# Transposes of the scan interleaved behind one wait, and the output stage's loads issued by ScalarE

### Which function is being tuned?

```python
def step(S, inp):
    w_t, k_t, v_t, kk_t, a_t = inp[:5]
    s_kk = jnp.einsum('nbhvk,nbhk->nbhv', S, kk_t)
    S = S * w_t[..., None, :] - s_kk[..., :, None] * (kk_t * a_t)[..., None, :] + v_t[..., :, None] * k_t[..., None, :]
    y_t = jnp.einsum('nbhvk,nbhk->nbhv', S, inp[5]) if emit else None
    return S, y_t

def rwkv7_output(y, r, k_dir, v, z, r_k, ln_gain, ln_bias, w_out):
    yh = split_heads(y)
    mean = jnp.mean(yh, axis=-1, keepdims=True)
    var = jnp.mean(jnp.square(yh - mean), axis=-1, keepdims=True)
    yn = ((yh - mean) * lax.rsqrt(var + RWKV_LN_EPS)).reshape(y.shape) * ln_gain + ln_bias
    bonus = jnp.sum(split_heads(r)[None] * split_heads(k_dir) * r_k, axis=-1, keepdims=True) * split_heads(v)[None]
    out = (yn + jnp.sum(bonus, axis=0).reshape(y.shape)).astype(z.dtype)
    return (out * jax.nn.silu(z)) @ w_out
```

### What was edited?

In `chosen_dve` the wait for the product "Q" of the step before stands ahead of all four transposes, and the transposes alternate between the two destinations. The event `(s, "out")` is still given at the fourth. In the output stage the 16 loads of `bon` and `z` and the two of the residual are issued by ScalarE: the 16 ahead of its first activation, the residual's within its loop, after groups 3 and 7. SyncE issues only the four slabs, with no wait between them but for the slots.

```diff
@@ chosen_dve
-    rows = b.T16 if n == 0 else b.Q16
+    rows, other = (b.T16, b.Q16) if n == 0 else (b.Q16, b.T16)
     e.wait_ge(*S_.act_blocks.at(s, "S"))
-    for dst in (b.Q16, b.T16):
-        if s and dst is b.T16:
-            e.wait_ge(*S_.inverse_made.at(s - 1, 1, "Q"))
-        for k in range(2):
-            x = b.turned[:, 512 * k:512 * k + 512]
-            if dst is rows:
-                e.transpose(dst.rearrange("p h (b k m) -> p b m h k", b=2, k=2)[:, k],
-                            x.rearrange("p (f m) -> p m f", m=16)).then_inc(*solved.next())
-            else:
-                e.transpose(dst.rearrange("p h (b k i) -> p b i h k", b=2, k=2)[:, k],
-                            x.rearrange("p (k i m) -> p i k m", k=2, i=16)).then_inc(*solved.next())
-    S_.blocks_solved.values[s, "out"] = S_.blocks_solved.n
+    if s:
+        e.wait_ge(*S_.inverse_made.at(s - 1, 1, "Q"))
+    for k in range(2):
+        x = b.turned[:, 512 * k:512 * k + 512]
+        e.transpose(rows.rearrange("p h (b k m) -> p b m h k", b=2, k=2)[:, k],
+                    x.rearrange("p (f m) -> p m f", m=16)).then_inc(*solved.next())
+        e.transpose(other.rearrange("p h (b k i) -> p b i h k", b=2, k=2)[:, k],
+                    x.rearrange("p (k i m) -> p i k m", k=2, i=16)).then_inc(
+            *solved.next((s, "out")) if k else solved.next())
     yield
@@ output_sp
-    S_, b = pl.S, pl.outp
-    loads, res = (S_.bz0, S_.bz1, S_.bz2, S_.bz3), pl.G["res"].rearrange("k p n -> p k n")
-    for k in range(8):
-        e.dma_start(b.bo[:, k, :], pl.G["bon"][k]).then_inc(*loads[k // 2].next())
-        e.dma_start(b.zz[:, k, :], pl.G["z"][k]).then_inc(*loads[k // 2].next(*(["in"] if k % 2 else [])))
-        if k == 0:
-            slab_load(pl, e, ("rw_out", 0), pl.ins["rw_out"][0])
-    slab_load(pl, e, ("rw_out", 1), pl.ins["rw_out"][1])
-    e.wait_ge(*S_.centred.at(3, 1))
-    e.dma_start(pl.R[:, 0:4, :], res[:, 0:4, :]).then_inc(*S_.res_in.next("in"))
-    slab_load(pl, e, ("rw_out", 2), pl.ins["rw_out"][2])
-    e.wait_ge(*S_.centred.at(7, 1))
-    e.dma_start(pl.R[:, 4:8, :], res[:, 4:8, :]).then_inc(*S_.res_in1.next("in"))
-    slab_load(pl, e, ("rw_out", 3), pl.ins["rw_out"][3])
+    for m in range(4):
+        slab_load(pl, e, ("rw_out", m), pl.ins["rw_out"][m])
@@ output_act
-    S_, b = pl.S, pl.outp
+    S_, b, Y = pl.S, pl.outp, pl.R
+    loads = (S_.bz0, S_.bz1, S_.bz2, S_.bz3)
     for event in ends(pl, "scan"):
         e.wait_ge(*event)
+    for k in range(8):
+        e.dma_start(b.bo[:, k, :], pl.G["bon"][k]).then_inc(*loads[k // 2].next())
+        e.dma_start(b.zz[:, k, :], pl.G["z"][k]).then_inc(*loads[k // 2].next(*(["in"] if k % 2 else [])))
...
         if s:
             root(s - 1)
+        if s in (3, 7):
+            part = slice(s - 3, s + 1)
+            e.dma_start(Y[:, part, :], pl.G["res"].rearrange("k p n -> p k n")[:, part, :]).then_inc(
+                *(S_.res_in if s == 3 else S_.res_in1).next("in"))
```

### What does the profiler show before the change?

The page is one execution under the profiler, slowest core; times in us unless marked ns, Lnnn a source line. Parts: engine busy times, 40 slices in busy tenths (PEclk is TensorE's granted clock), DMA queues, the critical chain, the costliest instruction groups (busy, mean ns, idle before and its releaser), DMA issues.

```text
span 5335.2 us, 63185 instructions
## 1 busy us (share of the span) xinstructions
PE 4952.2 (93%) x27502; PEld 2753.1 (52%) x27502; DVE 1480.8 (28%) x2779; ACT 1074.7 (20%) x2066; POOL 323.9 (6%) x302
## 2 busy tenths in 40 slices
PE   7878999987899999999998978988899999989999
PEld 3444444444444444665454557877544555544444
DVE  1272120227222010110324146665311344410100
ACT  1121000012200012110214123433211333311210
POOL 0110000011000000000014100000000011000000
PEclk9879999987999999999999989999999999989999
DMA  3232212213212211111134222121311000101211
GB/s 114 84 123 78 79 67 75 73 72 126 87 71 74 71 53 63 49 52 41 63 128 134 102 84 72 52 71 28 119 54 53 22 26 27 41 25 70 87 71 55
DMA packets 91874, 378.39 MB, mean 71 GB/s; under 512 B 8144, under 2 KB 33744, under 8 KB 62160
## 3 DMA queue, kind: packets, MB, share of 16 engines
q1 hardware_dynamic: 78048, 327.44, 17.2%
q0 software_dynamic: 9808, 37.75, 2.1%
q10 hardware_dynamic: 3744, 9.14, 0.5%
HBM read 334.46 MB, written 39.85 MB: 70 GB/s over the span
## 4 chain that ended last, share of the span: by engine, by line
PE 69%; DVE 4%; ACT 2%; issue 2%; DMA 0%; POOL 0%; POOLq 0%; DVEq 0%; ACTq 0%; SPq 0%
PE ps L521 29%; PE ps L333 20%; PE ps L542 5%; PE ps L3265 2%; PE ps L1720 1%; PE ps L3192 1%; PE ps L339 1%; PE ps L3276 1%; PE ps L2370 1%; PE ps L3195 1%; PE ps L3191 1%; PE ps L921 1%; PE ps L3193 1%; PE ps L2320 0%; PE ps L1751 0%
## 5 line engine op out<-in xcount | busy, mean ns | idle before, releaser
L521 PE MATMUL ps<-A,W 128*128 128x512 f32 (+1 forms) x5408 | 2167.3, 561 | 23.4 <-DVE A L1643 6.2
L521 PEld LDWEIGHTS ps<-A,W 128*128 128x128 f32 x5408 | 1028.1, 191 | 1119.6 <-issue 1076.8
L333 PE MATMUL ps<-A,W 128*128 128x512 f32 (+3 forms) x2368 | 665.1, 445 | 13.7 <-DMA W<-in_rw_in 6.0
L333 PE MATMUL ps<-A 64*64 64x64 f32 (+3 forms) x8416 | 511.1, 242 | 114.1 <-ACT A L3418 23.1
L333 PEld LDWEIGHTS ps<-A 64*64 64x64 f32 (+2 forms) x8416 | 471.0, 153 | 223.5 <-issue 142.3
L333 PEld LDWEIGHTS ps<-A,W 128*128 128x128 f32 (+2 forms) x2368 | 352.9, 174 | 303.9 <-issue 273.3
L542 PE MATMUL ps<-W,A 128*128 128x512 f32 (+1 forms) x896 | 366.1, 572 | 1.8 <-ACT A L1507 1.8
L542 PEld LDWEIGHTS ps<-W,A 128*128 128x128 f32 x896 | 173.2, 194 | 192.9 <-issue 186.5
L435 ACT ACTIVATE A<-R 128x512 f32<-128x512 f32 (+1 forms) x96 | 52.6, 574 | 779.7 <-DVE R L1517 354.9
L1637 DVE SCALAR_TENSOR_TENSOR A<-ps,V,A 128x512 f32<-128x512 f32 (+1 forms) x48 | 31.0, 661 | 486.9 <-PE ps L333 486.3
L1517 DVE SCALAR_TENSOR_TENSOR R<-ps,MOD,R 128x512 f32<-128x512 f32 (+1 forms) x48 | 31.7, 662 | 439.8 <-PE ps L521 438.5
(11 more groups left out here) (353 smaller groups left out, 4238.1 us busy)
## 6 DMA issues: line engine op xcount, KB each, us to landing
W<-in_ada SPq DMA_DIRECT2D x48, 1024.0 KB, 5.4
W<-in_w_up SPq DMA_DIRECT2D x44, 1024.0 KB, 4.8
W<-in_w_down SPq DMA_DIRECT2D x32, 704.0 KB, 4.0
W<-in_w_in SPq DMA_DIRECT2D x18, 1024.0 KB, 4.8
W<-in_sgu_v SPq DMA_DIRECT2D x16, 1024.0 KB, 4.8
W<-in_sgu_u SPq DMA_DIRECT2D x16, 1024.0 KB, 4.7
W<-in_sgu_z SPq DMA_DIRECT2D x16, 1024.0 KB, 4.8
W<-in_sgu_o SPq DMA_DIRECT2D x16, 1024.0 KB, 4.8
```

Source lines behind the costliest of these rows:

```text
L333: r = e.matmul(out, a, b, start=start and i == 0, stop=stop and i == len(pairs) - 1, skip_group_check=loose)
L521: t = e.matmul(ps, w[:, k, c:c + mc], x(k, seg), start=k == 0, stop=k == kt - 1)
```

### How fast was the old version?

| | |
|---|---|
| median of three runs | 5342.55 us |
| profiled execution | 5337.04 us, span 5335.2 us |
| granted TensorE clock, mean | 0.955 |
| TensorE busy | 4952.2 us, 93% |
| VectorE busy | 1480.8 us, 28% |
| ScalarE busy | 1074.7 us, 20% |
| scan and its lead-in, 3126 to 3770 us | TensorE 558.77 us busy, VectorE 385.72 us, ScalarE 234.39 us; clock 0.94 |
| head of the output stage, 3770 to 3800 us | TensorE 23.07 us busy, ScalarE 11.30 us; DMA share 0.96, 366 GB/s |
| the first 18 loads of the program, from ScalarE's queue | issues of `in_xT` take 453/516/2877 ns (min/median/max), the last starts at 19.0 us |

### Faster or slower?

Change in run time: +0.89%.

The changed kernel took 5392.24 us (median of five runs, 5370.88 to 5400.62) against 5341.03 us before (median of five, 5337.04 to 5347.6). The ratio is 1.0089, 95% interval 1.0065 to 1.0113, which is 35 to 60 us. The profiled execution took 5381.13 us with a span of 5379.3 us, 44.1 us more than the span of before, at a mean granted clock of 0.949 (0.955 before).

What follows compares the result with a forecast made beforehand. The prediction took TensorE to set the pace in both stages, waiting for VectorE in the scan and ScalarE in the output stage. 19.5 + 11 = 30.5 us gave 5373 us, between 5358 and 5386.

Steps and rivals of the forecast that it cites:

- the output stage's term: Head of the output stage: 16 issues by ScalarE move its first activation from 3771.06 to about 3781 us, taken as +11 us.
- the sum's silence: Whole kernel: the sum held only 19.5 us for the scan and 11 us for the output stage, 30.5 us together.
- Which work of the scan is delayed: Scan, VectorE: the first pair of transposes (2.05 us) moves behind product "Q", and all that follows comes about 2 us later.
- ten times 1.95 = 19.5 us: Scan: the wait occurs 11 times, ten in steps with affected transposes; TensorE loses 1.95 us in each, 19.5 us.
- such moments: Scan, VectorE: idle time of up to 0.5 us in some steps, to be taken off the delay of about 2 us.
- The place of the wait: Scan: TensorE, idle 1.97 us until VectorE's output addition releases it, was to idle longer by VectorE's delay.
- both signs of this: Output stage: issues may be held up as in the program's first loads (18 in about 19 us), with 4 MB of slabs simultaneous.
- the shorter figure: Output stage: the 16 issues, filling the queue from 3769.9 to 3780.9 us before, put the first activation at about 3781 us.
- The upper bound, 5386 us: Whole kernel: upper end of the forecast range, 5358 to 5386 us around 5373 us; slower given 0.93.

### Why the prediction had the direction right and the size too small

The main cause of the slowdown is that both edits put work of another engine ahead of an instruction that TensorE waits for. In the output stage ScalarE issues 16 loads before its first activation: the stage grew from 58.3 to 75.1 us, and the edit alone made the kernel 1.0052 times as long (1.0033 to 1.0070). In the scan VectorE's wait for a product stands ahead of four transposes and not of two: the scan grew from 577.1 to 593.9 us in the mean of six and four traces, and the edit alone made the kernel 1.0055 times as long (1.0035 to 1.0075). What failed in the prediction is the output stage's term, 11 us where 16.8 us were measured, and the sum's silence on what lies behind that stage, where 6.7 us were added.

**Which work of the scan is delayed: right.** The prediction said that the first pair of transposes, made until then while TensorE was still on the product, would move behind it and delay what follows on VectorE by about 1.95 us a step: the masked copies, which take TensorE's results out of PSUM, and the additions to the state and the output. The copies began 1.8 us after VectorE's release by the product before and 3.6 us after it in the changed kernel, 1.84 us later. With only the wait moved, and the transposes in their old order, TensorE had the same new wait for the copies (15.4 us in the scan), and the kernel took 1.0042 times as long (1.0015 to 1.0069).

**What TensorE loses by it: right in kind, somewhat too large.** The prediction took ten times 1.95 = 19.5 us, at the wait for the output addition. The loss is read from VectorE's release by the product to TensorE's first block of products behind the output addition. This took 6.5 to 7.1 us a step before and 8.35 to 8.39 us in the changed kernel, over the ten such parts of the scan 67.2 and 83.8 us: 16.6 us more. In all traces the ten parts came to 66.1 to 67.7 us with the scan as before and to 83.6 to 83.9 us with the wait ahead, 16.8 us more in the mean, which is all that the scan grew by in the mean. Of the 2.9 us that the prediction took too much, 0.9 us is time that VectorE already stood idle between the copies in two steps (0.38 and 0.49 us); the prediction named such moments and did not subtract them. The rest is that the pair delays what follows by 1.84 us or less, and not by its full 1.95 us. The place of the wait was off too: TensorE now stops first at its decay sums, the matmuls between the product and the output addition, for 1.99 us.

In the profiled pair TensorE's idle time in the scan grew by only 10.2 us, and 9.8 us came as busy time at a lower granted clock (0.92 instead of 0.94). That does not halve the cost of the wait. In one step the decay sums took 3.45 us and the wait behind them was 0.49 us; in the next they took 1.97 us and the wait was 1.97 us; the length from VectorE's release on was 8.38 and 8.37 us. Work that runs slowly while another engine's chain sets the pace takes the place of idle time.

**The clock: left out of the sum.** In the kernel before, about half of the scan steps have one stretch of about 4 us near or at 1.2 GHz, which begins about 1 to 2 us behind the 1.97 us of idle time; some have one of 7 to 18 us. In the changed kernel such stretches are 7 to 12 us long in most steps from the fourth on, and 92 us of the scan pass at 1.2 GHz instead of 65 (each microsecond counted by how far its granted clock lies below full speed, half speed being all of it). Two stretches of the changed kernel and one of the kernel before show the two lengths (clock is the third number from the end):

```profile
3378.00:3389.00 11.00, 9.80 (x104) 8.63 (x104) 3.53 (x7) 1.74 (x4) 0.00 (x0) 0.54 0.66 190
```

```profile
3273.00:3277.00 4.00, 3.45 (x8) 2.53 (x8) 3.94 (x7) 0.96 (x3) 0.00 (x0) 0.57 0.94 321
```

```profile
3272.80:3276.80 4.00, 4.00 (x69) 4.00 (x68) 0.00 (x0) 0.00 (x0) 0.00 (x0) 0.57 1.09 269
```

The first two are of the changed kernel, the third of the kernel before. Outside the ten parts named above the scan took 506.8 us before and 510.3 us in the changed kernel: 3.4 us of the profiled pair's difference. These lengths vary for unaltered code too: the kernel before had between 65 and 92 us at 1.2 GHz in its scan over four traces, at an idle time of 65.6 to 66.7 us. The Trainium skill, TensorE: Matmul & The Clock Gate, Part 1, says that the clock gate judges activity in windows that run on freely and do not start anew with the kernel, so that one kernel meets them differently from run to run. The traces agree, with 508.2 to 519.2 us of TensorE time for the same work in the unedited kernel's scan. With the wait ahead, busy time was 519.1 us in the mean of four traces against 511.7 us in the mean of six, but the rest of the scan, outside those ten parts, was 510.2 us in the mean either way. So the traces show no cost of the clock in the scan beyond its spread, and they do not show which gap, placed where, lengthens a slow stretch.

**The output stage: right mechanism, term too small.** The prediction moved ScalarE's first activation from 3771.06 us to about 3781 us, behind the 16 issues, and took 11 us. The issues took 16.0 us, not 10 to 11; the activation came 16.2 us behind the end of the scan instead of 1.3 us, and the stage grew by 16.8 us (TensorE 14.5 us more idle and 2.3 us more busy, at a granted clock of 0.82 instead of 0.94). Ten loads went out at half a microsecond each, and the next two held ScalarE for 4.27 and 2.94 us. The prediction named both signs of this, the program's first 18 loads in about 19 us and the 4 MB of slabs at the same moment, and still took the shorter figure. Two of those first issues had taken 4.47 and 2.88 us, also beside 4 MB on SyncE's queue. With the slabs held back until ScalarE had begun, no issue took more than 0.98 us, all took 8.7 us, and the stage was 68.5 us, 10.1 us longer than before: the 11 us fit that kernel, not this one. The Trainium skill, DMA: Bandwidth & Descriptors, Queues, rings and completion order, says that each DMA engine takes turns between the queues that have work for it; the trace agrees, as the loads of `z` landed after 14.9 us (median) beside the slabs on the other queue and after 8.1 us without them.

**What lies behind: missing.** The profiled execution had 6.7 us more behind the output stage, in code that no edit touches; nothing in the sum allowed for that. One later trace of the unedited kernel had 7.1 us more there too, so it can come without any edit. But the other three of its four traces were short there and all seven traces of edited kernels long, and each half timed alone also lies above what its own part explains (1.0052 is 28 us against 17 in the output stage, 1.0055 is 29 us against 17 in the scan). How much of these 6.7 us the change brings about, and by what, stays open.

**The sum and the range.** 30.5 us were forecast, and 51 us measured by the medians (35 to 60 by the interval). The profiled pair differs by 44.1 us: 16.6 us by the delay in the scan, 3.4 us in the rest of the scan, 0.6 us ahead of it, 16.8 us in the output stage and 6.7 us behind. That the scan's 19.5 us came so near its 20.0 us in this pair is luck in part, a delay taken 2.9 us too large and 3.4 us left out. The other 7 us up to 51 are the choice of executions: the profiled one of the changed kernel lies 11 us below its median, that of the kernel before 4 us below. The upper bound, 5386 us, took neither a full hold-up of the issues nor the clock's spread into account; the single runs of the changed kernel alone were 30 us apart.

### What carries over to other kernels?

When a wait moves ahead of a group of instructions, follow the delayed engine's chain from its release to the last thing that the bottleneck engine needs from it, and subtract the idle moments that the chain already had: here 16.8 us over ten steps, not 19.5. The waits that the old profile shows are not enough, as the new first stop was a PSUM bank freed by copies. Nor does the bottleneck engine's idle time alone give the loss, since work that runs slowly inside the wait hides part of it. Loads that an engine issues ahead of its first compute cost their whole issue time at the head of a stage, and the issue time must be taken from a stretch with the same transfers in flight: 16 loads took 8.7 us alone and 16.0 us beside 4 MB from the other queue. Where TensorE's clock changes level in most iterations, leave the range room for it: two traces of one kernel differed by 11 us in busy time over a scan of 574 to 585 us.

### What did the runs show of the hardware?

- A load of 384 KB issued by ScalarE can hold it for 4.3 us, with ten such loads issued just before it and 4 MB on the other queue; with the other queue silent the longest was 0.98 us. The program's first loads from ScalarE, beside 4 MB from SyncE, show the like: 4.47 and 2.88 us.
- The same unedited stages of one program took different times: its scan 571.8 to 584.8 us over six traces, and all that precedes VectorE's first instruction of the scan 3101.1 to 3123.0 us over all traces.
- Matmuls slowed by the low clock cost nothing while another engine's chain sets the pace: decay sums of 3.45 us (mean granted clock 0.57 around them) and of 1.97 us stood in parts of 8.38 and 8.37 us between the same two instructions.
- One slot of transposes shows how tight such an order is: ahead of the product a pair costs nothing, behind it 1.68 us a step in the mean, and with all four at the end of the step TensorE had 0.88 us of a new wait in the step shown, which the profile books as "issue".
